# Shares, gating products and low parts of the first pair computed on GpSimd

**Profiler page.** One profiled execution on the slowest core, in us unless ns is written; L12 is line 12 of the kernel. 1 busy time (PEld: TensorE's weight loads), 2 busy tenths in 40 slices (PEclk: granted clock), 3 DMA queues, 4 the chain that ended last, 5 costly groups with the idle time before them and its releaser, 6 DMA issues.

```text
span 312.6 us, 4646 instructions; the slowest of 8 cores (299.7 to 312.6 us)
## 1 busy us (share of the span) xinstructions
PE 269.4 (86%) x1670; PEld 219.5 (70%) x1670; DVE 263.3 (84%) x414; ACT 187.0 (60%) x364; POOL 158.3 (51%) x117
## 2 busy tenths in 40 slices
PE   8899799999878798387879694798989999999782
PEld 8799699888768797386877662464656867666471
DVE  0495677787999899999999989998999998898785
ACT  1564557899899587899996910464410058795200
POOL 2007708166723871894484027995356217778011
PEclk9989989999999799679989999799999999999879
DMA  6967915952559897429960089322095000000011
GB/s 171 328 213 188 327 37 201 268 204 68 135 144 342 262 248 282 138 89 341 329 216 3 0 236 374 128 70 67 1 264 207 0 0 2 0 0 3 1 67 67
DMA packets 11990, 47.08 MB, mean 151 GB/s; under 512 B 1552, under 2 KB 1568, under 8 KB 10560
## 3 DMA queue, kind: packets, MB, share of 16 engines
q1 hardware_dynamic: 7328, 29.12, 28.7%
q0 software_dynamic: 4640, 17.68, 18.5%
HBM read 46.00 MB, written 1.05 MB: 150 GB/s over the span
## 4 chain that ended last, share of the span: by engine, by line
PE 43%; DVE 18%; DMA 15%; issue 8%; ACT 7%; POOL 7%; POOLq 1%; DVEq 0%; SPq 0%; ACTq 0%
PE psum L939 10%; DVE mask L1375 8%; PE psum L1237 6%; PE psum L988 5%; DMA xw_lo_whole<-x_windows 4%; DMA wo_hi<-w_out 3%; DMA late_w_hi<-w_tiles 3%; PE psum L1165 3%; PE psum L1167 3%; PE psum L1166 3%; DMA kk_lo_whole<-w_tiles 3%; DMA x_lo_whole<-x_parts 2%; ACT mask L857 2%; PE psum L1189 2%; PE psum L1191 2%
## 5 line engine op out<-in xcount | busy, mean ns | idle before, releaser
L1375 DVE TENSOR_SCALAR_CACHE_REDUCE mask<-score,bound 128x2048 bf16<-128x2048 f32 x32 | 75.0, 2345 | 0.9
L939 PE MATMUL psum<-xw_hi,w_hi 128*128 128x256 f32 (+1 forms) x112 | 34.0, 304 | 5.7 <-ACT gate_a L824 2.7
L939 PE MATMUL psum<-xw_lo,w_hi 128*128 128x256 f32 (+1 forms) x112 | 33.4, 298 | 0.0
L939 PE MATMUL psum<-xw_hi,w_lo 128*128 128x256 f32 (+1 forms) x112 | 33.3, 298 | 0.0
L895 ACT ACTIVATE prob_hi<-psum 128x512 fp32r<-128x512 f32 x28 | 16.8, 599 | 25.0 <-PE psum L1167 17.9
L657 POOL TENSOR_TENSOR w_lo<-w_lo_whole,w_hi 128x1024 fp32r<-128x1024 f32 x12 | 28.7, 2394 | 3.2 <-DMA w_hi<-w_tiles 2.7
L939 PEld LDWEIGHTS psum<-xw_hi,w_hi 128*128 128x128 f32 x112 | 21.3, 190 | 8.0 <-issue 7.4
L902 ACT ACTIVATE prob<-psum 128x512 f32<-128x512 f32 x12 | 7.2, 599 | 30.6 <-PE psum L1169 22.4
L657 POOL TENSOR_TENSOR x_lo<-x_lo_whole,x_hi 128x2048 fp32r<-128x2048 f32 x3 | 13.8, 4604 | 22.6 <-ACT x_hi L734 22.6
L1166 PE MATMUL psum<-qa_mix,ka_mix 128*128 128x512 f32 x40 | 24.0, 600 | 0.0
L988 PE MATMUL psum<-x_hi,kk_hi 128*128 128x256 f32 x64 | 19.8, 309 | 2.8 <-POOL x_lo L657 2.0
(11 more groups left out here) (236 smaller groups left out, 895.1 us busy)
## 6 DMA issues: line engine op xcount, KB each, us to landing
w_lo_whole<-w_tiles SPq DMA_DIRECT2D x14, 512.0 KB, 7.8
x_lo_whole<-x_parts SPq DMA_DIRECT2D x6, 1024.0 KB, 9.2
w_hi<-w_tiles POOLq DMA_DIRECT2D x12, 512.0 KB, 6.0
wo_hi<-w_out POOLq DMA_DIRECT2D x8, 512.0 KB, 8.5
late_w_lo_whole<-w_tiles SPq DMA_DIRECT2D x6, 512.0 KB, 8.3
late_w_hi<-w_tiles POOLq DMA_DIRECT2D x6, 512.0 KB, 10.5
wo_lo_begin_whole<-w_out SPq DMA_DIRECT2D x6, 512.0 KB, 9.1
x_lo_whole<-x_parts SPq DMA_DIRECT2D x4, 512.0 KB, 9.9
```

The source lines that it names most:

```text
L939: last = pe.matmul(o, a, b, start=(n == 0), stop=(n == len(triples) - 1))
L1375: v.tensor_scalar(mask[:, columns(1)], score[:, columns(1)], bound[:, :], None, ALU.is_ge, ALU.add, accum_out=tests[:, 0, 1:2]).then_inc(c ...
```

**Timings so far.**

| what | value |
|---|---|
| median of 3 runs | 311.79 us (310.93 to 313.37) |
| time of the profiled execution | 314.43 us |
| its span, slowest core (core 3) | 312.6 us; the cores 299.7 to 312.6 us |
| granted TensorE clock, by core | 0.929 to 0.962 |
| busy | TensorE 269.4 us (86%), VectorE 263.3 (84%), ScalarE 187.0 (60%), GpSimd 158.3 (51%) |
| L1548 `shares` on VectorE, 4 times | 0.691 / 0.906 / 1.153 us (least, median, most) |
| L1566 `yt` on VectorE, 8 times | 0.416 to 0.419 us |
| L1575 `ya_lo` on VectorE, twice | 0.685 and 0.692 us |
| L1232 spread, slot 0 | 1.02 us on TensorE from 215.03 |
| L1559 `share_gate`, slot 0 | 0.68 us on VectorE from 216.07 |

**Task.**

```python
proj = jnp.einsum('bld,dc->blc', x, w_in)
qa, ka, va, ga, qi, ki, wi, qb, kb, vb, gb = jnp.split(proj, offsets, axis=-1)
ya = sparse_indexed_attention(qa, ka, va, qi, ki, wi, slopes[0::2])   # top-k keys, softmax, values
yb = sink_window_attention(qb, kb, vb, sinks, slopes[1::2])
y = jnp.concatenate([ya * jax.nn.silu(ga), yb * jax.nn.silu(gb)], axis=-1)
x = layer_norm(ALPHA * x + jnp.einsum('blc,cd->bld', y, w_out), g, b)
```

**Patch.** Slots 0 and 1: the product that makes `shares` and the two gating products that write `yt` run on GpSimd; the reciprocal and `share_gate` stay on VectorE. The low part `ya_lo` of pair 0 runs on GpSimd too. Slots 2 and 3 and pair 1 are as before. GpSimd's order has the new pieces after the low parts of units 7 and 11; VectorE's order loses `split_ya` of pair 0 and is otherwise kept.

```diff
@@ GPSIMD_ORDER @@
-low_a load_wo_hi low_a*6 load_wo_hi low_a*4 load_wo_hi low_a split_wo*4 add_a*11 root*2
+low_a load_wo_hi low_a*6 load_wo_hi low_a share_a gate_a low_a*3 load_wo_hi low_a share_a gate_a split_ya split_wo*4
+add_a*11 root*2
@@ VECTOR_ORDER @@
-share_a test move count test move level gate_a select scan_max*3 share_a scan_max gate_a scan_max*10 split_ya
-scan_max*2 place_max*2 residual low_a add_a low_a*2 ...
+share_a test move count test move level gate_a select scan_max*3 share_a scan_max gate_a scan_max*12 place_max*2
+residual low_a add_a low_a*2 ...
@@ gpsimd @@
+            def share_out(s):
+                pool.wait_ge(a_share_t, s + 1)
+                pool.wait_ge(const_in[0], 16 * 3)
+                if s:
+                    pool.wait_ge(a_spread, s)
+                g.tensor_tensor(shares[:, :, :], ident[:, :].unsqueeze(1).broadcast_to([P, 4, P]),
+                                share_t[:, :].unsqueeze(2).broadcast_to([P, 4, P]), ALU.mult).then_inc(a_share, 1)
+
+            def gate_out(s):
+                pool.wait_ge(a_share_gate, s + 1)
+                pool.wait_ge(a_left, s + 1)
+                q = slice(CH * s, CH * s + CH)
+                for i in range(2):
+                    mine = [t.rearrange("p (k i q) -> p k i q", i=2, q=CH)[:, :, i, :] for t in (out_a[0:HD, :], share_gate[:, :])]
+                    g.tensor_tensor(yt[HD * i:HD * i + HD, 0:4, q], *mine, ALU.mult).then_inc((a_half_gated, a_gated)[i], 1)
+                    pool.wait_ge((a_half_gated, a_gated)[i], s + 1)
+
+            def split_ya():
+                pool.wait_ge(a_gated, PAIRS)
+                pool.wait_ge(ya_hi_ok, 1)
+                g.tensor_tensor(ya_lo[:, :, 0:P], yt[:, 0:4, 0:P], ya_hi[:, :, 0:P].bitcast(F32), ALU.subtract).then_inc(ya_lo_ok, 1)
+
@@ vector @@
             def share_out(s):
                 dve.wait_ge(a_turned_sum, s + 1)
                 dve.wait_ge(b_gated, SLOTS)
+                if s:
+                    dve.wait_ge(a_share, s)
                 v.reciprocal(share_t[:, :], psum[:, spread_bank(s), 0:4]).then_inc(a_share_t, 1)
-                dve.wait_ge(a_share_t, s + 1)
-                if s:
+                if s in SUMMED:
+                    dve.wait_ge(a_share_t, s + 1)
                     dve.wait_ge(a_spread, s)
-                v.tensor_tensor(shares[:, :, :], ident[:, :].unsqueeze(1).broadcast_to([P, 4, P]),
-                                share_t[:, :].unsqueeze(2).broadcast_to([P, 4, P]), ALU.mult).then_inc(a_share, 1)
+                    v.tensor_tensor(shares[:, :, :], ident[:, :].unsqueeze(1).broadcast_to([P, 4, P]),
+                                    share_t[:, :].unsqueeze(2).broadcast_to([P, 4, P]), ALU.mult).then_inc(a_share, 1)
 
             def gate_out(s):
 
                     dve.wait_ge(a_joined, s - SUMMED[0] + 1)
                 if s == 0:
                     dve.wait_ge(gate_a_ok, 4)
+                else:
+                    dve.wait_ge(a_gated, s)
                 q = slice(CH * s, CH * s + CH)
                 v.tensor_tensor(share_gate[:, :].rearrange("p (h q) -> p h q", q=CH),
                                 psum[0:HD, spread_bank(s), :].rearrange("p (h q) -> p h q", q=CH), gate_a[:, :, q],
                                 ALU.mult).then_inc(a_share_gate, 1)
-                dve.wait_ge(a_share_gate, s + 1)
-                for out in (ya_hi, yt) if s in SUMMED else (yt,):
-                    for i in range(2):
-                        mine = [t.rearrange("p (k i q) -> p k i q", i=2, q=CH)[:, :, i, :] for t in (out_a[0:HD, :], share_gate[:, :])]
-                        last = v.tensor_tensor(out[HD * i:HD * i + HD, 0:4, q], *mine, ALU.mult)
-                    if out is ya_hi and s % 2:
-                        last.then_inc(ya_hi_ok, 1)
-                last.then_inc(a_gated, 1)
-
-            def split_ya(p):
-                dve.wait_ge(a_gated, 2 * p + 2)
-                dve.wait_ge(ya_hi_ok, p + 1)
-                rows = slice(P * p, P * p + P)
+                if s in SUMMED:
+                    dve.wait_ge(a_share_gate, s + 1)
+                    for out in (ya_hi, yt):
+                        for i in range(2):
+                            mine = [t.rearrange("p (k i q) -> p k i q", i=2, q=CH)[:, :, i, :] for t in (out_a[0:HD, :], share_gate[:, :])]
+                            last = v.tensor_tensor(out[HD * i:HD * i + HD, 0:4, q], *mine, ALU.mult)
+                        if out is ya_hi and s % 2:
+                            last.then_inc(ya_hi_ok, 1)
+                    last.then_inc(a_gated, 1)
+
+            def split_ya():
+                dve.wait_ge(a_gated, SLOTS)
+                dve.wait_ge(ya_hi_ok, PAIRS)
+                rows = slice(P, 2 * P)
                 v.tensor_tensor(ya_lo[:, :, rows], yt[:, 0:4, rows], ya_hi[:, :, rows].bitcast(F32), ALU.subtract).then_inc(ya_lo_ok, 1)
 
             def residual(p, m):
```

More of the change, by code:

```diff
@@ L247 @@
 scan_max*4 count place_max test move count test place_max move count test move count test move count test move count
-share_a test move count test move level gate_a select scan_max*3 share_a scan_max gate_a scan_max*10 split_ya
-scan_max*2 place_max*2 residual low_a add_a low_a*2 add_a low_a add_a low_a*3 add_a*2 low_a*4 add_a residual add_a
-low_a add_a low_a*4 add_a low_a add_a low_a*2 add_a low_a add_a low_a join_a add_a low_a*2 add_a low_a share_a low_a
-add_a low_a add_a gate_a add_a low_a*2 share_a join_a gate_a split_ya norm residual*2 norm
+share_a test move count test move level gate_a select scan_max*3 share_a scan_max gate_a scan_max*12 place_max*2
+residual low_a add_a low_a*2 add_a low_a add_a low_a*3 add_a*2 low_a*4 add_a residual add_a low_a add_a low_a*4 add_a
+low_a add_a low_a*2 add_a low_a add_a low_a join_a add_a low_a*2 add_a low_a share_a low_a add_a low_a add_a gate_a
+add_a low_a*2 share_a join_a gate_a split_ya norm residual*2 norm
 """
@@ L504, in core_kernel @@
         a_share_gate = sem("a_share_gate")
+        a_half_gated = sem("a_half_gated")
         a_gated = sem("a_gated")
@@ L727, in _ @@
                 "low_a": (low_a, [unit for unit in UNITS if low_on_pool(*unit)]),
-                "add_a": (add_a, [unit for unit in UNITS if unit[0] in SUMMED and add_on_pool(*unit)]), "root": (root, each(PAIRS))})
+                "add_a": (add_a, [unit for unit in UNITS if unit[0] in SUMMED and add_on_pool(*unit)]), "root": (root, each(PAIRS)),
+                "share_a": (share_out, each(2)), "gate_a": (gate_out, each(2)), "split_ya": (split_ya, ONCE)})
         @block.scalar
@@ L1611, in _ @@
                 "join_a": (join_a, [(s,) for s in SUMMED]), "share_a": (share_out, each(SLOTS)), "gate_a": (gate_out, each(SLOTS)),
-                "split_ya": (split_ya, each(PAIRS)), "residual": (residual, QUARTERS), "norm": (norm, each(PAIRS))})
+                "split_ya": (split_ya, ONCE), "residual": (residual, QUARTERS), "norm": (norm, each(PAIRS))})
 def round12(a):
```

**Outcome.** Change in run time: +3.2%.

| | before | changed |
|---|---|---|
| first timing: median, all runs | 312.58 us (310.93 to 315.15) | 329.41 us (321.37 to 339.06) |
| ratio | 1 | 1.0315, interval 1.0259 to 1.0371 |
| profiled execution, span of the slowest core | 312.6 us (core 3) | 319.6 us (core 6) |
| busy: VectorE, GpSimd | 263.3, 158.3 us | 259.0, 168.5 us |
| TensorE's granted clock by core | 0.929 to 0.962 | 0.929 to 0.957 |

The kernel is slower. Some executions have cores at a granted clock of 0.77 to 0.88 instead of about 0.94 and take longer: the two of 336 and 339 us here are left out of the ratio, but in the first timings of the experiments not all could be, which may raise those ratios (all four with slot 0's gating back on VectorE have two such cores). VectorE did 4.3 us less work, and the end came later.

A forecast was written before the change was run, and what follows sets the result against it. VectorE was taken to set the pace, its select waiting for ScalarE's mask. Select 5.3 us late, slot 1 about 1 us more, about 1 us saved among the scans: plus 5.3, 317.1 us, range 312.9 to 319.6.

The forecast's parts named there:

- GpSimd stands still under the select's 1.29 and 4.42 us operations: Slot 0's gating products on GpSimd, held while VectorE runs the select until about 223.0, end near 224, not 217.6.
- the low part and values of unit 8 bring ScalarE to unit 10 after 2.0 us: Behind slot 0's gating: low part of unit 8 to 225.3, its values, then unit 10's exponentials (1.1) to about 227.1.
- TensorE works on at its speed: Unstated assumption for TensorE's work behind slot 0's gating; the forecast has no term for a lower clock.
- Select resumes 5.3 us late: VectorE's select of pair 1 waits for ScalarE's mask, expected to end at 229.2 instead of 223.9.
- share_gate 0.55 us late: Slot 0: GpSimd's shares to 215.6, spread on TensorE to 216.6, then VectorE's product with the gate to 217.3.
- Slot 1 costs about 1 us: Slot 1, before the projections that wait for it: shares 0.6 slower and gating 0.5 slower, about 1 us added.
- About 1 us of VectorE's saving is kept among the scans: Among VectorE's scans, about 1 us of the work taken off it was to count against slot 1's cost.
- The way to the other side: Gating ends at 219, unit 8 about 1 us late, VectorE's 2.1 us saving won in full: 310.7 us; within 1% 0.16.

**Why the prediction was wrong.**

The direction was right, and so was the first half of the mechanism; the path behind it was priced too low. The forecast was plus 5.3 us (317.1 us, range to 319.6); measured was a ratio of 1.0315 (1.0259 to 1.0371), or about plus 9.8 us on 311.79. Timed a second time, the same kernel gave 1.0164 (1.0083 to 1.0246), near the forecast's 317.1; that would have been luck, as the stage in question was as long there (15.0 to 16.2 us). Why the two sets differ by more than their intervals isn't known.

**The main cause of the slower kernel** is that slot 0's gating products on GpSimd overlap the select on VectorE and are held there. From `share_gate` of slot 0, VectorE's product just ahead of the gating, to the point where the select goes on behind its wait for ScalarE's mask (L1412) the kernel before needs 8.0 us on every core, the changed one 16.0. With only slot 0's gating put back on VectorE that stage takes 8.4 us, and the kernel took 1.0054 of the time before (1.0009 to 1.0098; a first timing of fewer runs had given 1.0235, 1.0129 to 1.0342, and the two don't overlap); with nothing moved but this gating, 15.6 us and a ratio of 1.0324 (1.0205 to 1.0443). The hold itself is shown by the order of work: when VectorE started the select only after the gating, the two products took 1.5 us together instead of 6.5.

Point by point:

- *GpSimd stands still under the select's 1.29 and 4.42 us operations, so slot 0's gating ends some 6.7 us after share_gate.* Right: 6.6 us (215.10 to 221.68), counted from share_gate's end, on all cores. It was read from a 128x512 subtraction that took 2.45 instead of 1.27 us under the same scan. The Trainium skill, in "SBUF — State Buffer", section "Who interferes with whom", says that a VectorE instruction with two SBUF inputs contends with a GpSimd instruction that reads SBUF, and that it is the order of issue that decides which of the two blocks. The traces agree: the scan reads `same` twice, and it was itself lengthened, from 4.42 to 4.83 us, when a gating product had begun first.
- *From the end of the gating, the low part and values of unit 8 bring ScalarE to unit 10 after 2.0 us.* This is the step that failed, and its 3.5 us too little are most of the 4.5 us by which the first timing exceeded the forecast. ScalarE doesn't wait for unit 8 there but for the values of unit 7, whose `prob` buffer, one of three, unit 10 takes; and ahead of them TensorE's order puts a scan, the logits of unit 10 and a projection, all of which had waited with it. Before, these took 3.24 us (217.64 to 220.88); in the changed kernel 5.49 on the slowest core, and 4.6 to 5.7 on the others.
- *TensorE works on at its speed.* Assumed without a word, and wrong: after 6.54 us of waiting its granted clock was 0.50 from 220 to 225 us. With 26 unused matmuls in that wait it stayed at 1.00, those 5.49 us fell to 3.21, and the stage from 16.0 to 13.6. So of the 8.0 us that the stage grew, 5.7 are the longer gating (0.9 to 6.6 us from share_gate's end) and 2.3 the clock.
- *Select resumes 5.3 us late.* It was 8.0 later counted from share_gate. The forecast also had share_gate 0.55 us late (its end at 217.3 instead of 216.75), because GpSimd makes the shares only after a low part, at 1.27 us; the product took 1.03, and share_gate came 0.4 later, counted from ScalarE's exponentials ahead of it (1.69 to 2.08 us on the slowest cores).
- *Slot 1 costs about 1 us.* Right: from the reciprocal to the end of slot 1's gating it took 3.74 us before and 4.74 after.
- *About 1 us of VectorE's saving is kept among the scans.* Wrong: the stretch from the select to the last maximum grew from 27.2 to 27.8 us although VectorE had over 2 us less to do in it. It waited for TensorE instead (once for 1.53 us), whose projections had waited 0.86 us for slot 1's gating.
- *The way to the other side: GpSimd isn't held by the long scan, and 310.7 us come out.* No: one gating product took 4.73 us under it. Even with slot 0's gating off GpSimd the rest of the change made nothing faster (1.0054).

The sum as it should have stood: 0.4 for the shares, 5.7 for the held gating, 2.3 for the clock, 0.6 in the scans, or 9.0 us. From share_gate to the end the median core took 8.4 us more (96.6 to 105.0); the first timing gave 9.8, and the medians over all cores of the second 7.0 (309.2 to 316.2).

**What to carry to other kernels.**

Before work goes from VectorE to GpSimd, look at what VectorE does in the microseconds after: a short product placed under a long scan with both inputs in SBUF is paid at the scan's length, and the wait can pass on to a third engine, as here to TensorE. When a delay leaves TensorE idle, follow its whole order from the release to the next hand-over, and price the matmuls behind the wait at both clock levels, here 0.23 and 0.43 us apart. Where the cores of a kernel start a stage 10 us apart, as here, the difference of two events on all cores says in one execution what the slowest core's time can't.

**What the runs showed that was not expected.**

- The hold works both ways and piles up: with three subtractions of GpSimd spread over the select, VectorE's two operations grew from 5.71 us (1.29 + 4.42) to 7.81 (2.41 + 5.40), and one GpSimd subtraction from 1.27 to 4.51 us.
- Two inputs in SBUF aren't needed for a hold: the select's first operation reads one tensor (`score`), and the gating product that began 0.15 us after it took 1.69 us instead of 0.74, as in slot 1.
- VectorE's maxima over `psum` and `mask`, with one input in SBUF, held nobody: beside them GpSimd's subtractions of 128x1024 took 2.37 us each (two in 4.74 us from 239.72 in the kernel before), as away from them (2.36).
- Filling a wait of TensorE with unused matmuls gave back 2.3 us of 8.0 in that stage without touching what caused the wait.
